# A mixture-of-experts stage on TensorE: 96 tokens as 64 and 32 columns in place of three times 32

**Trace summary.** How to read it: one execution, slowest core, us unless ns; L and a number is a source line. 1 busy time by engine, 2 the same in 40 slices (tenths; PEclk the granted TensorE clock), 3 DMA queues, 4 the chain that set the end, 5 groups by cost and what they waited for, 6 DMA issues and landing times.

```text
span 1622.3 us, 34378 instructions
## 1 busy us (share of the span) xinstructions
PE 1559.3 (96%) x15486; PEld 1035.6 (64%) x15486; DVE 619.8 (38%) x1049; ACT 437.8 (27%) x674; POOL 37.6 (2%) x32
## 2 busy tenths in 40 slices
PE   8999999999999999999999999999989998899986
PEld 7987776899988987676765434554345542355422
DVE  4686866555645786856411110102001020010100
ACT  4564523544534564524300110001000010000110
POOL 0000030000000000030100000000000000000000
PEclk9999999999999999999999999999999999999999
DMA  7533313445654433324999999999999999999995
GB/s 296 175 130 130 130 65 119 182 161 205 234 188 175 156 130 130 130 93 163 427 403 383 414 427 426 426 425 427 427 427 425 424 427 428 426 426 426 424 428 228
DMA packets 41698, 473.25 MB, mean 292 GB/s; under 512 B 4752, under 2 KB 4880, under 8 KB 6224
## 3 DMA queue, kind: packets, MB, share of 16 engines
q1 hardware_dynamic: 41040, 468.86, 71.6%
q0 software_dynamic: 512, 2.17, 0.4%
HBM read 469.97 MB, written 1.05 MB: 290 GB/s over the span
## 4 chain that ended last, share of the span: by engine, by line
PE 75%; DMA 12%; DVE 9%; ACT 3%; issue 1%; SPq 0%; DVEq 0%; ACTq 0%
PE bank L627 66%; DMA pairs_high<-stream 11%; DVE ring_a_r L1893 2%; DVE arena L1893 2%; PE bank L1083 1%; PE bank L1315 1%; DVE arena L1899 1%; ACT high_a L1523 1%; DVE arena L2091 1%; DMA smalls<-small 1%; ACT arena L1586 1%; DVE arena L2088 1%; PE bank L1075 1%; DVE xn L1893 1%; DVE arena L2272 0%
## 5 line engine op out<-in xcount | busy, mean ns | idle before, releaser
L627 PE MATMUL bank<-pairs_high,hsel 128*32 128x256 f32 (+1 forms) x4320 | 333.0, 408 | 8.2 <-DMA pairs_high<-stream 7.5
L627 PEld LDWEIGHTS bank<-pairs_high,hsel 128*32 128x32 f32 (+1 forms) x4320 | 162.2, 114 | 166.7 <-issue 76.8
L1893 DVE TENSOR_TENSOR ring_a_r<-ring_a,high_a 128x2048 fp32r<-128x2048 f32 x81 | 186.2, 2304 | 91.2 <-ACT high_a L1523 90.9
L1893 DVE TENSOR_TENSOR arena<-arena,bank 128x256 f32<-128x256 f32 (+2 forms) x122 | 44.5, 392 | 445.3 <-ACT arena L1807 432.5
L1523 ACT ACTIVATE high_a<-ring_a 128x2048 fp32r<-128x2048 f32 x81 | 155.2, 1917 | 79.4 <-PE bank L627 74.4
L627 PE MATMUL bank<-pairs_high,actT 128*32 128x256 f32 (+1 forms) x2048 | 165.5, 413 | 10.1 <-DMA pairs_high<-stream 10.1
L627 PE MATMUL bank<-hT_h,ring_a_r 128*128 128x256 f32 x592 | 168.2, 284 | 0.0
L627 PE MATMUL bank<-pairs_low,hsel 128*32 128x256 f32 (+1 forms) x1952 | 161.3, 415 | 5.4 <-DMA pairs_low<-stream 5.4
L627 PE MATMUL bank<-high_a,hT_h 128*128 128x512 f32 x384 | 155.1, 404 | 2.4 <-DVE ring_a_r L1893 2.2
L1807 ACT ACTIVATE arena<-bank 128x256 f32<-128x256 f32 (+1 forms) x84 | 26.2, 346 | 477.3 <-PE bank L627 477.3
L627 PE MATMUL bank<-high_a,hT_l 128*128 128x512 f32 x384 | 150.0, 391 | 0.0
(11 more groups left out here) (348 smaller groups left out, 1696.8 us busy)
## 6 DMA issues: line engine op xcount, KB each, us to landing
pairs_high<-stream SPq DMA_DIRECT2D x113, 2048.0 KB, 31.9
pairs_low<-stream SPq DMA_DIRECT2D x54, 2048.0 KB, 32.1
ring_a<-stream SPq DMA_DIRECT2D x107, 1024.0 KB, 4.8
pairs_low<-stream SPq DMA_DIRECT2D x2, 1024.0 KB, 36.3
resid<-x SPq DMA_DIRECT2D x2, 512.0 KB, 4.2
smalls<-final_g POOLq DMA_DIRECT2D x2, 512.0 KB, 8.2
y<-xn SPq DMA_DIRECT2D x2, 512.0 KB, 4.2
consts<-const SPq DMA_DIRECT2D x1, 1013.5 KB, 8.4
```

Source lines behind the costliest of these rows:

```text
L627: ins = mm(o, lhsT, rhs, start=start, stop=stop)
L1893: return v.tensor_tensor(o, i0, i1, op)
```

**Old kernel.**

| | us |
|---|---|
| median of 3 runs | 1623.16 (1623.1 to 1624.68) |
| the profiled execution | 1624.12 |
| its span in the trace | 1622.3 |
| TensorE matmul busy | 1559.3 (96%) |
| VectorE busy | 619.8 (38%) |
| ScalarE busy | 437.8 (27%) |

**Reference program.**

```python
def swiglu(t, w1, w3, w2):
    return (jax.nn.silu(t @ w1) * (t @ w3)) @ w2

def moe_swiglu(h, router, w1, w3, w2):        # 8 experts, 1024 -> 3584 -> 1024, 2 per token
    ...
    top_v, top_i = lax.top_k(logits, TOP_K_EXPERTS)
    top_p = jax.nn.softmax(top_v, axis=-1)
    gate = jnp.sum(jax.nn.one_hot(top_i, N_EXPERTS, dtype=jnp.float32) * top_p[..., None], axis=1).astype(h.dtype)
    y = jnp.zeros_like(t)
    for e in range(N_EXPERTS):
        y = y + gate[:, e:e + 1] * swiglu(t, w1[e], w3[e], w2[e])
    return y.reshape(b, s, d)
```

**Patch.** The wide places get a third way. Of the 96 tokens, 64 are taken as two products of 64 columns with N=512, into one bank, and 32 as four products of 32 columns with N=256, into the next bank. The gates of the 64 tokens are transposed on TensorE (`turn`) and copied by ScalarE, as in a narrow place; those of the other 32 tokens are transposed by VectorE. The copies out of the banks after `down` follow the new layout.

```diff
+THIRDS_WAY, MIXED_WAY = 1, 2
+WAY = [0 if not wide else MIXED_WAY for p, wide in enumerate(WIDE)]
...
+        def by_sides(bank0, lhsT64, lhsT32, weights, rhs, first, last):
+
+            for half in range(2):
+                smm(pb[bank0][64 * half:64 * half + 64, :], lhsT64, weights[:, 512 * half:512 * half + 512], first, last)
+            for q in range(4):
+                o = pb[bank0 + 1][32 * q:32 * q + 32, 0:256]
+                cols = rhs(q)
+                if len(cols.shape) == 4:
+                    o = o.rearrange("p (w m f) -> p w m f", w=2, m=4)
+                ins = smm(o, lhsT32, cols, first, last)
+            return ins
...
-                    ins = by_thirds(2 * (g % 2), hsel[:, c, :], lambda q: by_quadrant[:, q, :, :, :], c == 0, c == KC - 1)
+                    if wide == MIXED_WAY:
+                        ins = by_sides(2 * (g % 2), hsel[:, c, 0:64], hsel[:, c, 64:HOLD], weights, lambda q: by_quadrant[:, q, :, :, :], c == 0, c == KC - 1)
+                    else:
+                        ins = by_thirds(2 * (g % 2), hsel[:, c, :], lambda q: by_quadrant[:, q, :, :, :], c == 0, c == KC - 1)
...
         def turn(tag, wide, k, g):
-            if wide:
+            if wide == THIRDS_WAY:
                 return
...
+                    at = 4 * (b // 4) + 2 * (b % 2) + b % 4 // 2
+                    if wide == MIXED_WAY:
+                        ins = by_sides(4, actT[:, at, 0:64], actT[:, b, 64:HOLD], weights, lambda q: weights[:, 256 * q:256 * q + 256], b == 0, b == EXP_BLOCKS - 1)
+                    elif wide:
                         ins = by_thirds(4, actT[:, b, :], lambda q: weights[:, 256 * q:256 * q + 256], b == 0, b == EXP_BLOCKS - 1)
...
         def turned(tag, wide, k, g):
-            if wide:
+            if wide == THIRDS_WAY:
                 return
-            act_e.wait_ge(sem(tag + "turned"), sum(not w for w in WIDE[:k]) * EXP_GROUPS + (g + 1))
+            act_e.wait_ge(sem(tag + "turned"), sum(w != THIRDS_WAY for w in WAY[:k]) * EXP_GROUPS + (g + 1))
+            if wide == MIXED_WAY:
+                act_e.wait_ge(sem(tag + "thirdT"), sum(w == MIXED_WAY for w in WAY[:k]) * EXP_GROUPS + (g + 1))
...
-        def yexp_more(tag, s):
+        def yexp_more(tag, s, way):
             act_e.wait_ge(sem(tag + "down"), s + 1)
-            for r in range(THIRDS):
+            if way == MIXED_WAY:
+                a(yexp[0:64, 512:D], pb[4][64:P, :], ACT.Copy)
+                for q in range(2, 4):
+                    ins = a(yexp[64:HOLD, 256 * q:256 * q + 256], pb[5][32 * q:32 * q + 32, 0:256], ACT.Copy)
+            for r in range(0 if way == MIXED_WAY else THIRDS):
...
         def gate_up(tag, wide, k, g):
             ve.wait_ge(sem(tag + "silu"), k * EXP_GROUPS + (g + 1))
-            if not wide:
+            if wide != THIRDS_WAY:
...
+                if wide == MIXED_WAY:
+                    ve.wait_ge(sem(tag + "act"), k * EXP_GROUPS + (g + 1))
+                    third = act[:, g % 2, 256:384].rearrange("p (m f) -> p m f", m=4)
+                    v.transpose(actT[:, 4 * g:4 * g + 4, 64:HOLD], third).then_inc(sem(tag + "thirdT"), 1)
                 return
```

More of the change, by code:

```diff
@@ L1412, in down @@
                     weights = raw(n).rearrange("p (k n) -> p k n", k=2)[:, i, :]
-                    if wide:
+                    at = 4 * (b // 4) + 2 * (b % 2) + b % 4 // 2
+                    if wide == MIXED_WAY:
+                        ins = by_sides(4, actT[:, at, 0:64], actT[:, b, 64:HOLD], weights, lambda q: weights[:, 256 * q:256 * q + 256], b == 0, b == EXP_BLOCKS - 1)
+                    elif wide:
                         ins = by_thirds(4, actT[:, b, :], lambda q: weights[:, 256 * q:256 * q + 256], b == 0, b == EXP_BLOCKS - 1)
                     else:
-                        at = 4 * (b // 4) + 2 * (b % 2) + b % 4 // 2
                         ins = by_halves(4, actT[:, at, :], weights, b == 0, b == EXP_BLOCKS - 1)
@@ L1475, in _ @@
         pe.wait_ge(sem("main_pick"), 1)
-        gather("main_", WIDE[0])
+        gather("main_", WAY[0])
         for i in range(EXPERTS):
-            expert("main_", FIRST_EXPERT + i * EXP_PIECES, WIDE[i], WIDE[i - 1] if i else None,
-                   WIDE[i + 1] if i + 1 < EXPERTS else None, i, i - 1 if i else None)
+            expert("main_", FIRST_EXPERT + i * EXP_PIECES, WAY[i], WAY[i - 1] if i else None,
+                   WAY[i + 1] if i + 1 < EXPERTS else None, i, i - 1 if i else None)
         yexp_ready("main_", EXPERTS - 1)
@@ L1827, in yexp_high @@
             if wide:
-                yexp_more(tag, s)
+                yexp_more(tag, s, wide)
                 act_e.wait_ge(sem(tag + "yexp_more"), o + 1)
@@ L1856, in _ @@
         for i in range(EXPERTS):
-            expert("main_", WIDE[i], WIDE[i - 1] if i else None, i, i - 1 if i else None, sum(WIDE[:i - 1]) if i else None)
+            expert("main_", WAY[i], WAY[i - 1] if i else None, i, i - 1 if i else None, sum(WIDE[:i - 1]) if i else None)
         root = stat[:, 140:141]
@@ L2464, in yexp_in @@
                 ve.wait_ge(sem(tag + "down"), s + 1)
-                for r in range(THIRDS):
+                if wide == MIXED_WAY:
+                    v.tensor_copy(yexp[0:64, 0:512], pb[4][0:64, :])
+                    for q in range(2):
+                        ins = v.tensor_copy(yexp[64:HOLD, 256 * q:256 * q + 256], pb[5][32 * q:32 * q + 32, 0:256])
+                for r in range(0 if wide == MIXED_WAY else THIRDS):
                     for q in range(2):
@@ L2530, in _ @@
         for i in range(EXPERTS):
-            expert("main_", WIDE[i], WIDE[i - 1] if i else None, i, i - 1 if i else None, lambda: choose_place(i + 1))
-        yexp_in("main_", EXPERTS - 1, WIDE[-1])
+            expert("main_", WAY[i], WAY[i - 1] if i else None, i, i - 1 if i else None, lambda: choose_place(i + 1))
+        yexp_in("main_", EXPERTS - 1, WAY[-1])
         more = ve.value_load(over_i[0:1, 0:1], min_val=0, max_val=1)
```

**Predicted.** The prediction took the weight stream to set the pace, except in the first wide place, where TensorE does. There 2.6 + 3.4 - 1.8 gave about +4 us, hence 1627 us, range 1622 to 1637.

**Effect.** Change in run time: +4.4%.

The kernel became slower: 1694.55 us (median of 5, 1694.21 to 1695.72) against 1623.16 us, a ratio of 1.0437 (1.0425 to 1.0449), or +71 us. The profiled execution has a span of 1692.8 us.

A forecast was written before the change was run, and what follows sets the result against it.

The forecast's parts named there:

- the price of a change: In wide places, alternating 64- and 32-column products costs 0.02 us each time, 168 x 0.02 = 3.4 us per place.
- no full drain: Where 32-column products give way to 64-column ones, TensorE loses 0.04 us in the trace before and does not empty completely.
- The streaming: In wide places, eight blocks of products hardly change: 10.52 us the new way against 10.50 us.
- The transposes: In wide places, the two on TensorE cost 0.37 us per group, 7 x 0.37 = 2.6 us per place.
- the first wide place pays in full: From 800 to 900 us, loads wait for TensorE through a full ring; slower TensorE lengthens the kernel about one for one.
- the later places are free: Later wide places lose 6 us each, absorbed by TensorE's idle 11 us per pair of places.
- The prediction's own other case: At 0.09 us per change, wide places gain 15 us each, TensorE outlasts the stream in every pair, time passes 1640 us.
- The lighter instruction stream: Half the matrix instructions means a little less instruction loading beside the weight loads, credited 1 to 2 us.

**Why the prediction was wrong.**

The prediction said 1627 us (1622 to 1637), slower with chance 0.52; the measured time is 1694.55 us. The direction was right, the size was not.

**The main cause.** In a wide place each block of weights now takes two products of 64 columns and then four of 32, so TensorE changes its column width twice per block, some 160 times inside the groups of a place. Each change costs 0.144 us. With the order of the products altered so that the width changes twice per block, once per block and once per four blocks, a group of eight blocks has 15, 8 and 2 changes inside it; with the same products in all three it took 12.63, 11.62 and 10.76 us, and the kernel 1694.6, 1652.3 and 1624.9 us. With one change per four blocks 69.7 of the 71 us were gone, the transposes and the 64-column products still in place.

**The step that failed: the price of a change.** The prediction took 0.04 us from a single change in the trace before, where the last 32-column products of a wide place meet the first 64-column ones of a narrow place, and then used 0.02 us. The change stood there at its full price, in two parts that the reading lost. First, it put the 96 records of the 32-column products (each product shows as two) at 54.7 ns each, or 5.25 us, against 5.29 us until the next width began. The 54.7 ns came from a group of 10.50 us that itself had changes of width at its ends. Six groups in a row, with no change of width between them, stand in the same chain of waits:

```profile
810.57 62.30 PE bank L627 x1152
```

That is 54.1 ns a record, so 96 take 5.19 us and the next width began 0.10 us late, not 0.04. Second, it stopped at the first product of the new width. That one came with weights loaded only then, and the second pass followed after 0.49 us (weight loads at 1106.28 and 1106.77) where the later ones follow after 0.43: another 0.06 us. Together 0.16 us for this direction. Taking half of the smaller reading as the likelier mean had no row behind it. The term was 3.4 us per place for 168 changes; at 0.144 us it is 24 us.

The prediction also said that the change brings no full drain. The Trainium skill states in TensorEngine Tiling (Array Packing), section Tiling Modes, that a change of the tiling mode, other than a change of tile, drains TensorE. The trace agrees as far as it shows: weights of the new width are loaded only with its first product, after 0.41 or 0.81 us without a load. The ends of products are modelled, so a drain itself isn't seen.

**The streaming was right.** Without the changes, two 64-column passes and a third of the old twelve products were put at 10.52 us for eight blocks. With its two changes of width counted off, the group of 10.76 us leaves 10.47 us.

**The transposes** were put at 2.6 us a place from 0.37 us per group, and they take 0.37 us in the changed kernel too. But they are products of another width. What those 10.47 us hold beyond eight blocks of 1.29 us lies at the borders with them: by this estimate about 0.15 us per group, 1 us a place.

**That the first wide place pays in full was right.** With the new way in that place alone, it took 144.7 us in place of 118.7, 26.0 us longer, and the kernel 26 us (ratio 1.0151, 1.0129 to 1.0172). While the ring is full each load waits for TensorE, and in that run the time that the loads lost was not made up: they went on at 426 GB/s with a share of 1.01.

**That the later places are free hung on the size.** The prediction let 11 us of idle TensorE per pair of places, one wide and one narrow, absorb 6 us each. The 11 us are the idle time of one stretch, from 1300 to 1400 us. From the end of one wide place to the end of the next the kernel before took 195.0 us without a wait for loads, then 202.2 and 209.3, so there were about 0, 7 and 14 us to spare. A wide place that takes 26 us longer is beyond all of them: the changed kernel takes 220.7 us each time, never waiting for loads, and so ends 71 us later and not 26. The prediction's own other case named this, with 0.09 us per change and over 1640 us, and left it outside its range.

**The lighter instruction stream** was credited 1 to 2 us, and no run tests that. With one change of width per four blocks, the first wide place took 124.7 us in place of 118.7, and the kernel was only 1.9 us slower (0.3 to 3.7). In the profiled run that place ended 5.2 us later than before (923.61 against 918.38 us), and the last load that TensorE waited for landed 0.8 us later (1604.07 against 1603.27). Part of what came back lies in the loads: between 1000 and 1550 us they moved 427 GB/s against 426, about 1.3 us by that difference, and instruction loading over the kernel fell from 2.03 to 1.52 MB. Part lies at the end, where the loads of the kernel before ran thin sooner (241 GB/s between 1595 and 1600 us, against 423). What made room in either place was not tried.

**What to carry to other kernels.**

Products of different column widths belong in long runs of one width: with 1.3 us of work per block, two changes cost 22% of it, and one change per four blocks costs 3%. Before the number of changes between two forms of product is raised a hundredfold, the one that the trace already holds should be measured record by record, from the last product of the old form to the first evenly spaced one of the new, against a pace taken from undisturbed stretches. And when one side is said to have slack, it should be read for each place by itself, and the price at which it is used up belongs in the range.

**What the runs showed of the hardware.**

TensorE fetches the weights of the next products ahead while the width stays, and not across a change of width: the 64-column loads follow each other at 0.43 us, and after a change the first ones start together with their product, with 0.41 us without a load ahead of them coming from 32 columns and 0.81 us coming from 64. The price per change was the same, 0.144 and 0.143 us, between 15 and 8 and between 8 and 2 changes per group, so in these runs it simply adds up.
